# Feed forward of an encoder step: gate and up as seven block products for two thirds of the tokens

**Trace summary.** The page is one execution under the profiler, slowest core; times in us unless marked ns, Lnnn a source line. Parts: engine busy times, 40 slices in busy tenths (PEclk is TensorE's granted clock), DMA queues, the critical chain, the costliest instruction groups (busy, mean ns, idle before and its releaser), DMA issues. The chain is left out here.

```text
span 2968.9 us, 43643 instructions
## 1 busy us (share of the span) xinstructions
PE 2842.8 (96%) x15997; PEld 2661.3 (90%) x15997; DVE 1648.7 (56%) x2948; ACT 847.9 (29%) x1474; POOL 373.3 (13%) x495
## 2 busy tenths in 40 slices
PE   8999999999999999999989779899999999999998
PEld 7999999999989789999978668688899999999997
DVE  5444444444451378899454357677644444444445
ACT  4111111111132434554276425411321111111112
POOL 0000000000010034454130166410000000000000
PEclk9999999999999999999989899899999999999999
DMA  4111111111022112222210322442121111111111
GB/s 150 43 42 42 42 42 42 42 42 42 8 54 48 29 54 87 86 83 93 76 41 12 89 61 76 142 137 68 43 64 43 42 42 42 42 42 42 42 36 64
DMA packets 234890, 172.47 MB, mean 58 GB/s; under 512 B 45481, under 2 KB 216217, under 8 KB 234786
## 3 DMA queue, kind: packets, MB, share of 16 engines
q1 hardware_dynamic: 227634, 142.70, 16.7%
q10 hardware_dynamic: 4752, 18.94, 1.7%
q0 software_dynamic: 2400, 9.44, 0.9%
HBM read 136.51 MB, written 34.47 MB: 58 GB/s over the span
## 5 line engine op out<-in xcount | busy, mean ns | idle before, releaser
L524 DVE TENSOR_TENSOR ffn_prod<-ffn_silu,ffn_p_up 128x384 f32<-128x384 f32 x132 | 73.1, 554 | 758.8 <-ACT ffn_silu L432 758.8
L507 DVE SCALAR_TENSOR_TENSOR x<-ffn_p_down,x 128x512 f32<-128x512 f32 x738 | 474.8, 686 | 1.3 <-PE ffn_p_down L156 1.3
L156 PE MATMUL ffn_p_gate<-ffn_hT_hi,ffn_g_hi 128*128 128x384 f32 x1056 | 355.1, 336 | 2.3 <-DVE ffn_hT_lo L262 2.3
L156 PE MATMUL ffn_p_up<-ffn_hT_hi,ffn_u_hi 128*128 128x384 f32 x1056 | 353.6, 335 | 0.0
L156 PE MATMUL ffn_p_gate<-ffn_hT_lo,ffn_g_hi 128*128 128x384 f32 x1056 | 353.5, 335 | 0.0
L156 PE MATMUL ffn_p_gate<-ffn_hT_hi,ffn_g_lo 128*128 128x384 f32 x1056 | 353.4, 335 | 0.0
L156 PE MATMUL ffn_p_up<-ffn_hT_hi,ffn_u_lo 128*128 128x384 f32 x1056 | 353.0, 334 | 0.0
L156 PE MATMUL ffn_p_up<-ffn_hT_lo,ffn_u_hi 128*128 128x384 f32 x1056 | 352.8, 334 | 0.0
L432 ACT ACTIVATE ffn_silu<-ffn_p_gate 128x384 f32<-128x384 f32 x132 | 65.0, 492 | 860.5 <-PE ffn_p_up L156 860.5
L156 PE MATMUL ffn_p_down<-o_c_hi,o_t_lo 128*128 128x512 f32 x756 | 295.3, 391 | 0.0
L156 PE MATMUL ffn_p_down<-o_c_lo,o_t_hi 128*128 128x512 f32 x756 | 294.8, 390 | 0.0
(11 more groups left out here) (390 smaller groups left out, 5097.0 us busy)
## 6 DMA issues: line engine op xcount, KB each, us to landing
ffn_raw_g<-in_ffn_w_gate SPq DMA_DIRECT2D x44, 512.0 KB, 5.0
ffn_raw_u<-in_ffn_w_up SPq DMA_DIRECT2D x44, 512.0 KB, 6.1
ffn_raw_d<-in_ffn_w_down SPq DMA_DIRECT2D x44, 512.0 KB, 3.7
h_raw<-in_w_in SPq DMA_DIRECT2D x32, 512.0 KB, 3.9
projected_d<-sp_stage ACTq DMA_DIRECT2D x20, 576.0 KB, 2.8
conv_d<-sp_stage ACTq DMA_DIRECT2D x12, 576.0 KB, 3.2
dl_qkv<-conv_d SPq DMA_DIRECT2D x27, 256.0 KB, 3.8
x<-in_x_prompt SPq DMA_DIRECT2D x8, 512.0 KB, 7.2
```

The costliest lines, as they stand in the source:

```text
L156: mm = nc.tensor.matmul(out, stationary(k)[a], moving(k)[b], start=(start and at == 0 and i == 0), stop=(stop and 3 * at + i == n - 1))
L507: nc.vector.scalar_tensor_tensor(out=xs, in0=p_down[(NO * q + o) % 4][:], scalar=0.5, in1=xs, op0=ALU.mult, op1=ALU.add).then_inc(added, 1)
L524: nc.vector.tensor_tensor(prod[:, slot], silu[:, slot], p_up[slot][:, 0:TG], ALU.mult).then_inc(prod_done, 1)
```

**Timings so far.**

- time, median of 3: 2968.98 us (2968.97 to 2969.11)
- span of the profiled execution: 2968.9 us
- PE busy: 2842.8 us, 96%
- PEld busy: 2661.3 us, 90%
- DVE busy: 1648.7 us, 56%
- ACT busy: 847.9 us, 29%
- POOL busy: 373.3 us, 13%

**Computes.**

```python
D_MODEL = 1024
D_FF = 2816

def swiglu(x, w_gate, w_up, w_down):
    return (jax.nn.silu(x @ w_gate) * (x @ w_up)) @ w_down

x = x + 0.5 * swiglu(rms_norm(x, w['ffn1_norm']), w['ffn1_w_gate'], w['ffn1_w_up'], w['ffn1_w_down'])
...
x = x + 0.5 * swiglu(rms_norm(x, w['ffn2_norm']), w['ffn2_w_gate'], w['ffn2_w_up'], w['ffn2_w_down'])
```

**Patch.** For token groups 0 and 1, gate and up are no longer four block rows times columns but a Winograd form of Strassen's product: with A the weights (gate and up by the two halves of the inner dimension) and B the normed tokens (the halves by the two groups), seven block products (each 12 matmuls of 384 columns) stand in for eight. Token group 2 stays direct (`direct`). The four token sums T are made once for a feed forward, by GpSimd (`combine`). The four weight sums of a step are made by GpSimd from the raw slices (`sum_1` to `sum_4`), then split by ScalarE and VectorE. The sums of products are partly left to PSUM (p2 onto p1, p3 onto p5) and partly made by VectorE (`take_u2` to `take_c12`). The 18 down outputs of the block before are no longer in a row but spread behind the products (`DOWNS_AFTER`). Weight slices and their parts now have one buffer each, which is filled again within a step. Step 0 still makes the direct products. The core of the diff:

```diff
+NQ = 4
+FIRST_STRASSEN, LAST = 1, NF - 1
+B11, B21, B22, T1, T2, T3, T4 = range(7)
+RAWS = 4
+DOWNS_AFTER = (0, 1, 2, 2, 2, 2, 2, 3, 2, 2, 0)
...
+    def keep_block(self, act, t):
+        if t >= 6:
+            return
+        for half in range(2):
+            slot = (1, 3, 0, 2)[2 * (t // 3) + half]
+            self.nc.scalar.copy(self.blocks[:, slot, :, t % 3 * P:(t % 3 + 1) * P],
+                                self.pT[(2 * t + half) % 4][:]).then_inc(self.kept, 1)
+    def turn(self, pe, i):
+        if 4 <= i < 16:
+            pe.wait_ge(self.kept, i - 3)
+        super().turn(pe, i)
+    def combine(self, pool, j):
+        cols = slice(j * P, (j + 1) * P)
+        b12, b11, b22, b21 = (self.blocks[:, slot, :, cols] for slot in range(4))
+        pool.wait_ge(self.kept, 2 * (j + 3) + 2)
+        self.nc.gpsimd.tensor_tensor(b22, b22, b12, ALU.subtract).then_inc(self.combined, 1)
+        pool.wait_ge(self.combined, 4 * j + 1)
+        self.nc.gpsimd.tensor_tensor(b12, b12, b11, ALU.subtract).then_inc(self.combined, 1)
+        pool.wait_ge(self.combined, 4 * j + 2)
+        self.nc.gpsimd.tensor_tensor(b11, b22, b11, ALU.add).then_inc(self.combined, 1)
+        pool.wait_ge(self.combined, 4 * j + 3)
+        self.nc.gpsimd.tensor_tensor(b21, b21, b11, ALU.subtract).then_inc(self.combined, 1)
...
+            def down_high(n, slot=0):
+                act.wait_ge(d_in, 16 * n + 16)
+                if slot:
+                    act.wait_ge(p3_made, n)
+                elif known(n, 1):
+                    act.wait_ge(gate_lo, 2)
+                else:
+                    act.wait_ge(down, NO * n)
+                nc.scalar.copy(d_hi[:, slot], raw_d[:]).then_inc(dn_hi, 1)
+            def sum_high(n, j):
+                act.wait_ge(s_sum[j - 1], n)
+                nc.scalar.copy(s_hi[j - 1], s_raw[j - 1]).then_inc(s_high[j - 1], 1)
...
+            def keep_p1(n, x_bank):
+                act.wait_ge(p1_made, n)
+                act.wait_ge(act_lo, NG * n - 1)
+                nc.scalar.copy(ta[:], x_bank[:, 0:TG]).then_inc(p1_kept, 1)
...
+            def sum_1(n):
+                pool.wait_ge(u_in, 16 * n + 16)
+                if not known(n, 2):
+                    pool.wait_ge(p5_made, n - 1)
+                combine(n, 1, up_blocks[0], up_blocks[1], ALU.add)
+            def sum_2(n):
+                pool.wait_ge(g_in, 16 * n + 16)
+                if not known(n, 2):
+                    pool.wait_ge(p6_made, n - 1)
+                pool.wait_ge(s_sum[0], n)
+                combine(n, 2, s_raw[0], gate_blocks(n)[0], ALU.subtract)
+            def sum_3(n):
+                if not known(n, 2):
+                    pool.wait_ge(p7_made, n - 1)
+                combine(n, 3, gate_blocks(n)[0], up_blocks[0], ALU.subtract)
+            def sum_4(n):
+                if not known(n, 2):
+                    pool.wait_ge(p3_made, n - 1)
+                pool.wait_ge(s_sum[1], n)
+                combine(n, 4, gate_blocks(n)[1], s_raw[1], ALU.subtract)
+            def sums(n, q=0):
+                sum_1(n)
+                sum_2(n)
+                sum_3(n)
+                sum_4(n)
...
+            def sum_rest(n, j):
+                dve.wait_ge(s_high[j - 1], n)
+                if j <= 2:
+                    dve.wait_ge(s_sum[2 * j - 1], n)
+                nc.vector.tensor_tensor(s_lo[j - 1], s_raw[j - 1], s_hi[j - 1].bitcast(F32), ALU.subtract).then_inc(
+                    s_rest[j - 1], 1)
...
+            def take_u2(n, y_bank):
+                dve.wait_ge(p6_made, n)
+                dve.wait_ge(p1_kept, n)
+                nc.vector.tensor_tensor(ta[:], ta[:], y_bank[:, 0:TG], ALU.add).then_inc(u2_done, 1)
+            def take_u3(n, y_bank):
+                dve.wait_ge(p7_made, n)
+                dve.wait_ge(u2_done, n)
+                nc.vector.tensor_tensor(tb[:], ta[:], y_bank[:, 0:TG], ALU.add).then_inc(u3_done, 1)
+            def take_c22(n, y_bank):
+                dve.wait_ge(u3_done, n)
+                nc.vector.tensor_tensor(y_bank[:, 0:TG], tb[:], p_d[:, 0:TG], ALU.add).then_inc(c22_done, 1)
+            def take_c21(n, x_bank):
+                dve.wait_ge(p4_made, n)
+                nc.vector.tensor_tensor(tb[:], tb[:], x_bank[:, 0:TG], ALU.add).then_inc(c21_done, 1)
...
+            def take_c12(n):
+                dve.wait_ge(p3_made, n)
+                nc.vector.tensor_tensor(ta[:], ta[:], p_d[:, 0:TG], ALU.add).then_inc(c12_done, 1)
...
+            def step(n, q, last=False):
+                x_bank, y_bank = p_gu[q], p_gu[1 - q]
+                adds = (lambda outs: None) if last else (lambda outs: add_down(n - 1, 1 - q, outs))
+                if not known(n, 2):
+                    product_2(n - 1, y_bank)
+                down_rest(n - 1)
+                if not known(n, 2):
+                    keep_rest(n - 1, 2, td)
+                up_rest(n)
+                adds(range(0, 5))
+                take_u2(n, y_bank)
+                adds(range(5, 7))
+                adds(range(7, 9))
+                take_u3(n, y_bank)
+                take_c22(n, y_bank)
+                adds(range(9, 11))
+                take_c21(n, x_bank)
+                product_0(n)
+                if not last:
+                    sum_rest(n + 1, 1)
+                adds(range(11, 12))
+                keep_rest(n, 0, td, int(last))
+                adds(range(12, 14))
+                if not last:
+                    sum_rest(n + 1, 3)
+                take_c12(n)
+                if not last:
+                    gate_rest(n + 1)
+                product_1(n, y_bank)
+                adds(range(14, 16))
+                if not last:
+                    sum_rest(n + 1, 2)
+                keep_rest(n, 1, ta, int(last))
+                adds(range(16, 18))
+                if last:
+                    down_rest(n, 1)
+                    product_2(n, x_bank)
+                    keep_rest(n, 2, td, 1)
+                else:
+                    sum_rest(n + 1, 4)
...
-            split_gate_up(1, 1)
-            split_down(0, 0)
-            in_steps(dve, step, 0, NF - 2, lead=2)
-            step(NF - 2, (NF - 2) % 2)
-            step(NF - 1, (NF - 1) % 2, adds=False)
+            first_product(1)
+            keep_rest(0, 1, ta)
+            norm.keep_t_lo(dve, 0)
+            norm.keep_t_lo(dve, 1)
+            sum_rest(1, 2)
+            gate_rest(1)
+            first_product(2)
+            sum_rest(1, 1)
+            keep_rest(0, 2, tb)
+            sum_rest(1, 3)
+            sum_rest(1, 4)
+            norm.keep_t_lo(dve, 2)
+            norm.keep_t_lo(dve, 3)
+            in_steps(dve, step, 1, LAST)
+            step(LAST, LAST % 2, True)
...
+            def product(bank, hi, lo, slot, onto=False):
+                return three_passes(nc, bank[:, 0:TG], lambda k: (hi[:, k, :], lo[:, k, :]),
+                                    lambda k: (norm.bt_hi[:, slot, k, :], norm.bt_lo[:, slot, k, :]), range(NQ), not onto,
+                                    onto=onto)
+            def direct(bank, hi, lo, half):
+                return three_passes(nc, bank[:, 0:TG], lambda k: (hi[:, k, :], lo[:, k, :]),
+                                    lambda k: (norm.g2_hi[:, k, :], norm.g2_lo[:, k, :]),
+                                    range(NQ * half, NQ * half + NQ), half == 0, half == 1)
+            def blocked(j):
+                return [t.rearrange("p (k c) -> p k c", c=P) for t in (s_hi[j - 1], s_lo[j - 1])]
+            def step(n, q, downs=True):
+                x_bank, y_bank = p_gu[q], p_gu[1 - q]
+                first = known(n, 2)
+                at = 0
+                def some_down(unit):
+                    nonlocal at
+                    for _ in range(DOWNS_AFTER[unit] if downs else 0):
+                        if at == 0:
+                            pe.wait_ge(dn_lo, n)
+                        down_out(n - 1, 1 - q, at)
+                        at += 1
+                pe.wait_ge(gate_lo, n + 1)
+                if first:
+                    pe.wait_ge(silu_done[2], 1)
+                else:
+                    pe.wait_ge(prod_done, NG * n - 1)
+                product(x_bank, a1_hi, a1_lo, B11).then_inc(p1_made, 1)
+                some_down(0)
+                if first:
+                    pe.wait_ge(silu_done[1], 1)
+                else:
+                    pe.wait_ge(silu_done[2], n)
+                direct(p_c, a1_hi, a1_lo, 0)
+                some_down(1)
+                direct(p_c, a1_hi, a1_lo, 1).then_inc(dg_made, 1)
+                some_down(2)
+                pe.wait_ge(p1_kept, n)
+                product(x_bank, a1_hi[:, NQ:KD], a1_lo[:, NQ:KD], B21, True).then_inc(p2_made, 1)
+                some_down(3)
+                pe.wait_ge(s_rest[1], n)
+                pe.wait_ge(prod_done, NG * n)
+                if first:
+                    pe.wait_ge(norm.t_lo_ready, 2)
```

(268 more changed lines are left out.)

179 lines of the change are left out of this document (89 added, 90 removed).

**Effect.** Faster: a run takes 1.3% less time than it did.

| | before | after |
|---|---|---|
| time, median of 4 | 2969.05 us (2968.97 to 2970.56) | 2929.06 us (2926.39 to 2932.59) |
| ratio, with 95% interval | | 0.9865 (0.9851 to 0.9879) |
| span of the profiled execution | 2968.9 us | 2926.0 us |

A forecast was written before the change was run, and what follows sets the result against it. The prediction took TensorE, busy all the time in the feed forward, as the bound. From 2969 us it took 88 for removed matmuls, added 16 for waits and 18 for the starts: 2915 us, range 2890 to 2943.

The forecast's parts named there:

- The gain: Feed forward steps on TensorE: 12 matmuls of 384 columns fewer a step, 2.09 us each of 42 steps, 88 us saved.
- The loss within the steps: Waits between single units, tightest at the rest of the down weights before the first down output: 0.4 us a step, 16 us.
- The 18 down outputs are only moved: Down outputs on TensorE in each step: moved to other places, with no cost of their own counted in the sum.
- The start of the two feed forwards: First step of each feed forward: extra block copies, token sums and splits, about 9 us each, 18 us in all.
- The way to a slower kernel: VectorE, slowed beside GpSimd and held by its sums, stalls TensorE 2.2 us a step: 2991 us; chance of slower 0.07.

**Why the prediction was right.**

It forecast 2915 us, and 2929 us came; the range of 2890 to 2943 held it, and every term had its sign. Their sizes and places came out less exactly:

- **The gain was put at 88 us: one block product of eight, 12 matmuls of 384 columns, in 42 steps, with TensorE the bound before and after.** This is the main cause of the outcome and it is shown: TensorE is busy 299.94 of 300 us in the steps after the change, and when 12 matmuls a step were added back to the new form, and nothing else, the time rose from 2929.1 to 2997.4 us and a step by 1.82 us (12 x 0.1733 = 2.08, less a wait of 0.27 us that the extra matmuls covered). In the profiled executions the feed forwards grew by 77 us, and with the 11 us of covered wait that is the 88. With as many matmuls as before, the new form was 29 us slower than the old kernel (2997.4 against 2968.4 us).
- **The loss within the steps was put at 0.4 us a step, 16 us, and was 0.55 us, 22 us.** The prediction named one place, the rest of the down weights that comes behind the last product and the fourth sum, against the first down output 4 us into the step. That wait is there and takes 0.27 us: the rest ended at 316.34 us where the step began at 312.27, and with the first down output one product later the step fell from 35.73 to 35.49 us and the time to 2915.0 us. What the sum left out is the other half: the down outputs, spread in nine runs between the products, cost about 0.03 us a run, with TensorE's pitch at 0.23 to 0.24 us in place of 0.227 behind a change between 384 and 512 columns. "The 18 down outputs are only moved" was thus not quite free: four batches in place of the eight runs that were left with the first output later took another 0.12 us off a step (to 35.37 us; 2908.8 us in all), and with as many matmuls as before the spread step is 0.29 us longer than the old one.
- **The start of the two feed forwards was put at 18 us, and was about 19 us**: step 1, the first with block products, starts 7.4 and 6.0 us later, counted from the end of the part before it, and takes 38.7 us instead of 35.7 in both. The prediction counted the copies, sums and splits of the tokens, not what they do to the clock, so it is partly luck that the total fits so well. In the window of step 1 of the first feed forward the granted clock is 0.92:

```profile
59.17:97.87 38.70, 38.57 (x186) 35.84 (x187) 27.38 (x40) 8.66 (x14) 5.53 (x4) 0.92 0.14 41
```

  TensorE had stood idle for 5.3 us in front of it, and its first matmuls then follow each other every 0.32 us, later every 0.17; in the timeline of TensorE:

```profile
60.61 0.52 PE L159 MATMUL ffn_p_gu<-ffn_bt_lo,ffn_a_hi 128*128 128x384 f32 x1
60.93 0.52 PE L159 MATMUL ffn_p_gu<-ffn_bt_hi,ffn_a_lo 128*128 128x384 f32 x1
...
70.92 0.33 PE L159 MATMUL ffn_p_gu<-ffn_bt_lo,ffn_a_hi 128*128 128x384 f32 x1
71.09 0.33 PE L159 MATMUL ffn_p_gu<-ffn_bt_hi,ffn_a_lo 128*128 128x384 f32 x1
```

  That is the lower of the two clock levels (1.2 against 2.4 GHz). Some 18 matmuls at about 0.15 us more are 2.7 of the 3.0 us that this step 1 lost, so the wait was paid once more after it ended. The Trainium skill, "TensorE: Matmul & The Clock Gate" (What's actually happening), says that the throttled state is the default and activity releases it; the rows of this trace agree. In the second feed forward the 3.0 us are a wait of 1.2 us for the rest of the down weights and a granted clock of 0.96, in the window of this step 1:

```profile
2149.92:2188.60 38.68, 37.43 (x186) 34.72 (x187) 27.37 (x40) 8.66 (x14) 5.53 (x4) 0.96 0.15 42
```

  With the first down output one product later, the wait was 0.7 us, the clock 1.00, and the step took 36.6 us; with the down outputs in four batches there was no wait, but a clock of 0.95, and the step took 37.1 us. So the wait goes with another place of the down outputs; the clock fell in one of these two runs and not in the other. When step 1's weights were split ahead of most of the token sums, step 1 of the first feed forward began 4.9 us earlier, but took 0.8 us longer behind VectorE's backlog, and the second feed forward took 1.4 us more, so both together gained only 3 us. That the rest of the loss is work which VectorE and ScalarE have to do, and not its order, is likely, but not shown.
- **The way to a slower kernel was VectorE slowed beside GpSimd, 2.2 us of stall a step.** It did not come: in the steps TensorE has no wait but the 0.27 us and the changes of columns, and VectorE's adds take 0.69 us beside a GpSimd sum and 0.68 us without. VectorE is slowed at the start of the feed forwards, where the norm's scaling took up to 2.37 us in place of 1.285 beside the token sums; how much of the 19 us that makes is not shown.

The sum with the measured terms, 2969 - 87 + 22 + 19, gives 2923 us. The part between the feed forwards, with the same code, took from 1255.8 to 1261.1 us in the profiled executions of these kernels, and after the change it happened to be 2.3 us longer than before; with that the sum is 2925, against a span of 2926.0 us in the profiled execution. What the median lies above that is not traced; the four executions took from 2926.4 to 2932.6 us.

**What to carry to other kernels.**

Where one engine is busy all the time, work taken from it counts in full, and the price of a cheaper form is what it costs at its seams: here 1.53 of 2.08 us a step came through, and half of the rest was a wait of 0.27 us for one operand. Busy shares hide such a wait when instructions overlap; compare the starts of the same instruction in two steps, and then the pitch inside one. Before a long steady loop, price the start by itself, with the clock that an idle TensorE has lost.

**What the hardware showed that was not expected.**

VectorE and GpSimd slow each other where VectorE reads two operands from SBUF. The norm's scaling (128x1024, x and the gain in SBUF) took 1.285 us where no GpSimd sum ran beside it and up to 2.37 us where one did. Fifteen sums met it: of the seven that were under way when it began, six kept their 1.29 us; of the eight that began while it ran, seven took 2.15 to 2.27 us and one 1.63. In the timeline after, VectorE and GpSimd at the start of the second feed forward:

```profile
2128.63 1.29 POOL L410 TENSOR_TENSOR ffn_blocks<-ffn_blocks 128x512 f32<-128x512 f32 x1
2128.64 2.37 DVE L266 SCALAR_TENSOR_TENSOR ffn_room<-x,ffn_rstd,ffn_room 128x1024 f32<-128x1024 f32 x1
...
2130.00 2.16 POOL L412 TENSOR_TENSOR ffn_blocks<-ffn_blocks 128x512 f32<-128x512 f32 x1
```

The two seem not to share, but to take turns: VectorE seems to wait for the first sum's 1.29 us and to work 1.1 us more, and the next sum waits until VectorE ends at 2131.0. The Trainium skill has the contention ("SBUF — State Buffer", Who interferes with whom): a VectorE instruction with two SBUF inputs contends with a GpSimd instruction that reads SBUF; these rows agree. In the steps this costs almost nothing: VectorE's adds there, with one operand in PSUM, took 0.69 us beside a sum and 0.68 us without one, and the sums beside them 1.30 us; only the fourth weight sum, which meets a split of two SBUF operands, takes 1.63 us.
